# Every fourth weight chunk of a decoder-layer kernel sent as two transfers, of 120 and of 8 rows

## The chip, the cores and the metric

The kernel runs as one program on the 8 cores of one Trainium2 chip. The metric is the device time in microseconds of the slowest core, lower is better. Only cores 0, 2, 4 and 6 have work; on the other four every engine's block is skipped by a test on the core's number. A time is a median over runs of the same kernel.

## The reference, cut to what matters

One decoder layer is computed for 256 prompt positions with 16 learned tokens ahead of them, and for 8 sequences that decode one token each. All is float32.

```python
z   = rms_norm(x, g1) @ w_in              # D=2048 -> q 1024, k 256, v 256, and three conv parts of 1024
a   = banded attention with sinks and a relative bias (window 128)
c   = gb * conv3(gc * hc)
h   = x + rms_norm(concat(a, c) @ w_out, g2)
y   = h + rms_norm((silu(n @ w_gate) * (n @ w_up)) @ w_down, g4)   # n = rms_norm(h, g3), D_FF = 5632
```

Outputs are y for prompt and decode tokens and the new key, value and convolution caches. What matters for the change: every weight matrix is read once from HBM by each working core, and multiplied with few tokens (64 prompt tokens, 2 decode tokens and 2 tokens of overlap for each core, and 128 earlier ones for keys and values alone).

## The kernel before, in words

Each of the four working cores takes 64 of the 256 prompt tokens and 2 of the 8 decode tokens through the whole layer, with all weights. No data passes between cores.

The weights are cut on the host into 192 chunks, in the order of their use: 8 chunks for q, 4 for k and v, 8 each for the three convolution parts, 16 for the output projection, 96 for gate and up in three pairs of sets, and 44 for down. A chunk is 128 rows (one for each SBUF partition) of 2048 float32, so 8 KB a row and 1 MB in all; the 32 chunks of the last gate and up pair (`NARROW`, chunks 116 to 147) are 128 rows of 1536 float32, 6 KB a row and 768 KB. In HBM each chunk is contiguous.

SBUF holds a ring of `RING` = 13 slots (line 74). SyncE's block (lines 294 to 313) sends one transfer a chunk, on its own DMA queue, in order: line 306 for the narrow chunks and line 308 for the others. Ahead of chunk c, from the 14th on, it waits at line 303 until TensorE has used chunk c - 13. The current tokens `x_q` come ahead of chunk 0 (line 297), the earlier ones ahead of chunk 2 (line 300), and the last result goes out at line 311. Each slot has a semaphore `landed[c % RING]`, to which a transfer adds 16 when it has landed. TensorE waits for it at line 552, for 16 times the number of chunks that this slot has had.

TensorE then multiplies the chunk with 3 groups of 32 tokens (7 groups for k and v): the 128x32 operand is the weight of the array, the chunk's columns stream, and four such products stand side by side in the array's quarters (lines 553 to 571; line 565 for k and v, line 570 for all others). Each float32 product is two matmul instructions, so an ordinary wide chunk of the later sets is 24 instructions of 512 columns at line 570, and a chunk of the early sets 48 of 256 columns. The last of them adds one to `chunk_used` (line 574). Between chunks stand, at fixed chunk numbers, the small products of attention, transposes (line 491) and sums of squares (line 536). After the output projection TensorE waits for the norm that VectorE (lines 861, 864) and ScalarE (line 465) compute; after the down projection VectorE writes `y_sb` (line 882).

The queues: SyncE's carries the chunks, ScalarE's one transfer of constants at the start, GpSimd's the small inputs, caches and bias rows in the first part of the run. Nothing else is ordered against the chunks.

Of the kernel before, what the change touches and what calls it, by code (L numbers as in the profile page):

```python
# [13 lines left out]
P = 128  # L14
# [56 lines left out]
NARROW = [c for c in range(CHUNKS) if WIDTH[SET_OF[c]] * QUADS * PER[SET_OF[c]] < SLOT]  # L71
WIDE = [c for c in range(CHUNKS) if c not in NARROW]
H_TILE = [sum(FF_WIDTHS[:i]) * QUADS // P for i in range(len(FF_WIDTHS) + 1)]
RING = 13

V_PRE_MIX, V_CONV = 0, KT
NVEC = V_CONV + TAPS * CT
# [8 lines left out]
def build_program(nc, x_in, weights, narrow, cache_k, cache_v, state, rel_bias, sinks, sinks_dec,  # L86
                  key_mask, constants, gains, onehot, y_q, kv_rows, u_rows, k_cache, v_cache, bias_rows):
    with ExitStack() as ctx:
        def sem(name):
            return ctx.enter_context(nc.semaphore(name))  # L90

        def place(name, shape, start, dt=F32):

            size = 4
            for s in shape[1:]:
                size *= s
            end = start + -(-size // 32) * 32
            assert end <= nc.sbuf_usable_end, (name, end)
            return nc.alloc_sbuf_tensor_at(name, shape, dt, offset=start), end

        e = -(-nc.sbuf_base // 32) * 32

        ring, e = place("ring", [P, RING, SLOT], e)
        const, e = place("const", [P, NCONST], e)
# [69 lines left out]

        landed = [sem(f"landed{i}") for i in range(RING)]
        chunk_used, early_done = sem("chunk_used"), sem("early_done")
# [87 lines left out]
        def working(engine):  # L264

            return engine.If(engine.partition_id() % STEP == 0) if STEP > 1 else nullcontext()  # L266
# [27 lines left out]
        @block.sync  # L294
        def _(sp):
            with working(sp):
                sp.dma_start(x_q[:, 0:3], x_in[:, 0:3]).then_inc(x_in_own, 16)
                for c in range(CHUNKS):
                    if c == 2:
                        sp.dma_start(x_q[:, 3:GROUPS], x_in[:, 3:GROUPS]).then_inc(x_in_prev, 16)  # L300
                    if c >= RING:

                        sp.wait_ge(chunk_used, c - RING + 1)
                    if c in NARROW:
                        n = WIDTH[SET_OF[c]] * QUADS
                        sp.dma_start(ring[:, c % RING, 0:n], narrow[NARROW.index(c)]).then_inc(landed[c % RING], 16)
                    else:
                        sp.dma_start(ring[:, c % RING], weights[WIDE.index(c)]).then_inc(landed[c % RING], 16)
                for g in OWNS:
                    sp.wait_ge(y_ready, g + 1)  # L310
                    sp.dma_start(y_q[:, g], y_sb[:, g]).then_inc(y_stored, 16)
                sp.wait_ge(stored, 16 * 4)
                sp.wait_ge(y_stored, 16 * 3)
# [174 lines left out]
        def _(pe):  # L488
# [49 lines left out]
            with working(pe):  # L538
# [8 lines left out]
                for c in range(CHUNKS):  # L547
                    s_ = SET_OF[c]
                    n, last = WIDTH[s_], DEPTH[s_] - 1
                    shared = s_ < S_OUT  # L550
                    groups = (A, B, C) + (PREVS if s_ == S_KV else ())
                    pe.wait_ge(landed[c % RING], 16 * (c // RING + 1))
                    for i in range(PER[s_]):
                        k = (c - FIRST[s_]) * PER[s_] + i
                        for g in groups:
# [122 lines left out]
                    if c == E_PVD:  # L678
# [3 lines left out]
                        for values, probs in ((vc, pd_t), (v_new, pd_own)):  # L682
                            for i in range(NS):
                                for g in range(KVH):
# [3 lines left out]
                                    of = slice((i * KVH + g) * GROUP, (i * KVH + g) * GROUP + GROUP)  # L688
# [307 lines left out]
```

## Time and profile before

| | us |
|---|---|
| three runs | 577.20, 580.86, 585.29 |
| their median | 580.86 |
| span of the profiled execution, slowest core (4) | 583.4 |
| spans of the other working cores in it (0, 2, 6) | 562.4, 564.5, 571.2 |
| TensorE busy on core 4 | 537.8 |

No other time of the profiled execution is given; its span runs from the first to the last instruction of the core and stands beside the runs' times. The page is that of core 4. A busy time is the sum over an engine's instructions; a wait is put down to what ended it; the DMA share is the mean over the core's 16 DMA engines.

### The profile page before, as it was taken

What the parts mean: (1) busy time and instruction counts of PE and PEld (TensorE: products, weight loads), DVE (VectorE), ACT (ScalarE), POOL (GpSimd) and SP (SyncE); (2) the same over time, 40 slices, a digit from 0 to 9 for tenths busy, and PEclk for the clock granted to TensorE, in tenths of its full rate; (3) what the DMA queues carried; (4) which work ended last, traced back from release to release, by engine and by line L of the source; (5) the groups of instructions that cost most, each with busy time, mean ns of one, the idle gap of its engine ahead of it and who ended that gap; (6) DMA issues with size and microseconds to landing.
All of it is one profiled execution on the core that took longest, in us unless ns stands there. A gap on an engine that the chain in (4) does not pass through costs nothing.

```text
span 583.4 us, 12083 instructions; the slowest of 8 cores (6.8 to 583.4 us)
## 1 busy us (share of the span) xinstructions
PE 537.8 (92%) x5751; PEld 201.7 (35%) x5751; DVE 50.2 (9%) x96; ACT 48.9 (8%) x125; POOL 15.0 (3%) x27
## 2 busy tenths in 40 slices
PE   4699999999999699699999999999999999975995
PEld 3263355656322232122333333344443333311221
DVE  1030015212000400010010010010101000000002
ACT  3110015100100410010000010010100100000001
POOL 3000300000000000000000000000000000000000
PEclk9799999999999799899999999999999999998899
DMA  7999999899989888689999999999999999986501
GB/s 289 415 420 346 391 410 392 298 315 353 336 316 335 319 271 333 225 324 398 416 418 422 420 420 384 326 315 379 406 420 421 421 421 412 407 268 215 217 28 61
DMA packets 29616, 199.51 MB, mean 342 GB/s; under 512 B 3515, under 2 KB 3725, under 8 KB 8960
## 3 DMA queue, kind: packets, MB, share of 16 engines
q1 hardware_dynamic: 28368, 195.57, 87.0%
q0 software_dynamic: 1056, 2.96, 1.4%
q8 instruction: 45, 0.74, 0.5%
q10 hardware_dynamic: 144, 0.22, 0.1%
q14 instruction: 3, 0.02, 0.0%
HBM read 197.24 MB, written 1.50 MB: 341 GB/s over the span
## 4 chain that ended last, share of the span: by engine, by line
PE 73%; DMA 24%; DVE 1%; ACT 1%; SPq 1%; issue 0%; DVEq 0%
PE ps L570 64%; DMA ring<-in_weights 24%; PE ps L565 5%; PE ps L491 2%; DVE hp L861 0%; DVE hpg L864 0%; PE ps L665 0%; PE ps L649 0%; PE ps L654 0%; ACT h_op L481 0%; PE ps L628 0%; SPq L266 0%; DVE y_sb L882 0%; DVE zg L761 0%; ACT junk L374 0%
## 5 line engine op out<-in xcount | busy, mean ns | idle before, releaser
L570 PE MATMUL ps<-ring,xf 128*32 128x512 f32 (+1 forms) x2304 | 232.5, 565 | 7.4 <-DMA ring<-in_weights 6.6
L570 PEld LDWEIGHTS ps<-ring,xf 128*32 128x32 f32 x2304 | 74.7, 111 | 162.8 <-issue 145.8
L570 PE MATMUL ps<-ring,h_op 128*32 128x512 f32 x1056 | 119.0, 610 | 10.8 <-DMA ring<-in_weights 10.8
L570 PE MATMUL ps<-ring,xt 128*32 128x256 f32 x1536 | 89.4, 389 | 6.3 <-DMA ring<-in_weights 6.3
L570 PEld LDWEIGHTS ps<-ring,h_op 128*32 128x32 f32 x1056 | 34.0, 112 | 94.6 <-issue 73.2
L570 PEld LDWEIGHTS ps<-ring,xt 128*32 128x32 f32 x1536 | 49.5, 112 | 42.0 <-DMA ring<-in_weights 7.2
L570 PE MATMUL ps<-ring,mix 128*32 128x512 f32 x384 | 42.0, 593 | 1.1 <-DMA ring<-in_weights 1.1
L565 PE MATMUL ps<-ring,xt 128*32 128x512 f32 x224 | 27.8, 594 | 0.0
L570 PEld LDWEIGHTS ps<-ring,mix 128*32 128x32 f32 x384 | 12.0, 110 | 29.8 <-issue 22.2
L761 DVE TENSOR_TENSOR zg<-ps,gain 128x512 f32<-128x512 f32 x6 | 4.0, 687 | 166.3 <-PE ps L570 166.2
L374 ACT ACTIVATE junk<-ps 128x512 f32<-128x512 f32 x6 | 3.6, 597 | 160.0 <-PE ps L570 157.8
L869 DVE SCALAR_TENSOR_TENSOR gated<-ps,rstd,sig 128x512 f32<-128x512 f32 (+1 forms) x9 | 6.3, 706 | 117.8 <-ACT sig L478 117.4
L481 ACT ACTIVATE h_op<-ps 128x512 f32<-128x512 f32 (+1 forms) x9 | 4.7, 560 | 135.3 <-PE ps L491 135.3
L876 DVE SCALAR_TENSOR_TENSOR htok<-ps,rstd,gated 128x512 f32<-128x512 f32 (+1 forms) x9 | 6.4, 706 | 105.1 <-PE ps L570 104.6
L565 PEld LDWEIGHTS ps<-ring,xt 128*32 128x32 f32 x224 | 8.3, 110 | 18.2 <-issue 18.0
L478 ACT ACTIVATE sig<-ps,rstd 128x512 f32<-128x512 f32 (+1 forms) x9 | 5.9, 651 | 97.6 <-PE ps L570 97.4
L491 PE MATMUL ps<-const,x_q 128*128 128x128 f32 x28 | 4.8, 340 | 7.9 <-DMA const<-in_constants 7.9
L491 PEld LDWEIGHTS ps<-const,x_q 128*128 128x128 f32 x28 | 4.2, 177 | 8.3 <-DMA const<-in_constants 7.9
L766 DVE TENSOR_TENSOR xt<-ps,const 128x512 f32<-128x512 f32 x7 | 4.6, 686 | 28.2 <-PE ps L491 28.2
L491 PE MATMUL ps<-const,htok 128*128 128x128 f32 x33 | 4.8, 280 | 1.0 <-ACT h_op L481 1.0
L491 PE MATMUL ps<-const,hpg 128*128 128x128 f32 x12 | 3.3, 435 | 2.6 <-DVE hpg L864 2.6
L374 ACT ACTIVATE junk<-x_q 128x512 f32<-128x512 f32 x7 | 4.4, 630 | 8.8 <-DMA x_q<-in_x_in 8.7
(127 smaller groups left out, 118.3 us busy)
## 6 DMA issues: line engine op xcount, KB each, us to landing
ring<-in_weights SPq DMA_DIRECT2D x160, 1024.0 KB, 28.4
ring<-in_narrow SPq DMA_DIRECT2D x32, 768.0 KB, 13.8
x_q<-in_x_in SPq DMA_DIRECT2D x1, 1024.0 KB, 13.9
x_q<-in_x_in SPq DMA_DIRECT2D x1, 768.0 KB, 5.3
gain<-in_gains POOLq DMA_DIRECT2D x1, 768.0 KB, 14.1
bias<-bias_rows POOLq DMA_DIRECT2D x2, 384.0 KB, 9.4
out_y_q<-y_sb SPq DMA_DIRECT2D x3, 256.0 KB, 2.1
kc<-in_cache_k POOLq DMA_DIRECT2D x1, 256.0 KB, 7.3
```

Of the source, the lines that this page charges most:

```text
L374: nc.scalar.activation(junk[:], of, ACT.Square, accum_out=ss[:, at:at + 1]).then_inc(squared, 1)
L478: nc.scalar.activation(sig[:, g, 0:n], acc(S_FF + 2 * i, g), ACT.Sigmoid, scale=scale_of(N_HP, g)).then_inc(sig_ready, 1)
L481: nc.scalar.activation(by_tile(h_op[:, H_TILE[i]:H_TILE[i + 1], GN * g:GN * g + GN], n // P), by_quad(ps[:, H_BANK[g], 0:n], n // P), ACT. ...
L491: return nc.tensor.transpose(out, in_, ident[0:n, 0:n])
L565: mm = nc.tensor.matmul(acc(s_, g), operand(s_, g, k), ring[:, c % RING, at:at + 2 * KV], start=k == 0, stop=k == last)
L570: mm = nc.tensor.matmul(acc(s_, g)[GN * j:GN * j + GN], operand(s_, g, k), ring[:, c % RING, at:at + n], start=opens, stop=k == last, skip ...
L761: nc.vector.tensor_tensor(zg[:, g], acc(s_, g), gain[:, which], ALU.mult).then_inc(zg_ready, 1)
L766: return nc.vector.tensor_tensor(by_tile(xt[:, :, GN * g_at:GN * g_at + GN], SUBS), by_quad(ps[:, bank], SUBS), gains_.unsqueeze(3).broadc ...
L869: nc.vector.scalar_tensor_tensor(out=gated[:, g, 0:n], in0=acc(S_FF + 2 * i, g), scalar=scale_of(N_HP, g), in1=sig[:, g, 0:n], op0=ALU.mul ...
L876: nc.vector.scalar_tensor_tensor(out=htok[:, g, 0:n], in0=acc(S_FF + 2 * i + 1, g), scalar=scale_of(N_HP, g), in1=gated[:, g, 0:n], op0=AL ...
```

## The change

The count of chunks that each slot has had is replaced by a function, and where the chunk's number leaves 3 when divided by 4 (48 of the 192 chunks), SyncE sends two transfers in place of one: rows 0 to 119, then rows 120 to 127. Each adds 16 to the slot's semaphore, and TensorE waits for both. Bytes, order, ring and everything else stay.

```diff
 RING = 13
+SPARED, FIFTEEN = 4, 120
+
+def landed_by(c):
+    return 16 * sum(2 if i % SPARED == SPARED - 1 else 1 for i in range(c % RING, c + 1, RING))
...
                     if c in NARROW:
                         n = WIDTH[SET_OF[c]] * QUADS
-                        sp.dma_start(ring[:, c % RING, 0:n], narrow[NARROW.index(c)]).then_inc(landed[c % RING], 16)
+                        into, of = ring[:, c % RING, 0:n], narrow[NARROW.index(c)]
                     else:
-                        sp.dma_start(ring[:, c % RING], weights[WIDE.index(c)]).then_inc(landed[c % RING], 16)
+                        into, of = ring[:, c % RING], weights[WIDE.index(c)]
+                    if c % SPARED == SPARED - 1:
+                        sp.dma_start(into[0:FIFTEEN], of[0:FIFTEEN]).then_inc(landed[c % RING], 16)
+                        sp.dma_start(into[FIFTEEN:P], of[FIFTEEN:P]).then_inc(landed[c % RING], 16)
+                    else:
+                        sp.dma_start(into, of).then_inc(landed[c % RING], 16)
...
-                    pe.wait_ge(landed[c % RING], 16 * (c // RING + 1))
+                    pe.wait_ge(landed[c % RING], landed_by(c))
```

## Rows read from the trace of the kernel before

**Rows 1.** Page of core 4: busy time, and DMA in 40 slices of the span.
```profile
PE 537.8 (92%) x5751; PEld 201.7 (35%) x5751; DVE 50.2 (9%) x96; ACT 48.9 (8%) x125; POOL 15.0 (3%) x27
...
GB/s 289 415 420 346 391 410 392 298 315 353 336 316 335 319 271 333 225 324 398 416 418 422 420 420 384 326 315 379 406 420 421 421 421 412 407 268 215 217 28 61
```
**Rows 2.** Chain that ended last, core 4: start, length, what (us).
```profile
212.10 39.90 DMA ring<-in_weights
...
388.50 63.98 PE ps L570 x768
...
454.14 46.53 PE ps L570 x432
...
500.69 46.66 DMA ring<-in_weights
```
**Rows 3.** Waits of TensorE for weights, in the order core 4, 0, 0, 2, 2, 6: total us, times, longest.
```profile
PE ps L570 <- DMA ring<-in_weights: 24.8, 15, 5.7
...
PE ps L570 <- DMA ring<-in_weights: 5.9, 2, 5.6
PE ps L570 <- DMA ring<-in_narrow: 5.4, 5, 2.3
...
PE ps L570 <- DMA ring<-in_weights: 10.0, 4, 5.6
...
PE ps L570 <- DMA ring<-in_narrow: 3.3, 3, 1.7
...
PE ps L570 <- DMA ring<-in_weights: 17.4, 9, 5.4
```
**Rows 4.** Windows of core 4: stretch, length, busy PE/PEld/DVE/ACT/POOL, PE clock, DMA share, GB/s.
```profile
277.00:350.00 73.00, 72.66 (x676) 22.63 (x672) 4.51 (x6) 3.74 (x6) 0.00 (x0) 1.00 1.01 419
...
487.00:547.00 60.00, 49.62 (x416) 13.33 (x408) 0.00 (x0) 0.00 (x0) 0.00 (x0) 0.91 0.84 310
```
**Rows 5.** Timeline of TensorE, core 4, its end: start, length, count [idle before].
```profile
517.53 2.78 PE L570 MATMUL ps<-ring,h_op 128*32 128x512 f32 x24 [1.45 <-DMA ring<-in_weights]
522.49 4.48 PE L570 MATMUL ps<-ring,h_op 128*32 128x512 f32 x24 [2.18 <-DMA ring<-in_weights]
...
538.97 7.72 PE L570 MATMUL ps<-ring,h_op 128*32 128x512 f32 x48 [4.06 <-DMA ring<-in_weights]
547.39 28.58 PE L570 MATMUL ps<-ring,h_op 128*32 128x512 f32 x264 [0.70 <-DMA ring<-in_weights]
```
**Rows 6.** DMA of core 4 from 553 to 572 us, 40 slices, packets and queue.
```profile
GB/s 17 34 17 35 17 34 52 34 35 17 34 17 34 17 35 17 34 17 34 35 17 34 17 34 17 34 17 34 34 17 34 17 34 52 35 17 34 17 34 17
DMA packets 71, 0.53 MB, mean 28 GB/s; under 512 B 8, under 2 KB 8, under 8 KB 8
...
q1 hardware_dynamic: 69, 0.50, 6.2%
```
**Rows 7.** Chain that ended last, core 0: its last DMA piece and what follows.
```profile
409.64 29.96 DMA ring<-in_weights
...
439.64 7.93 PE ps L570 x72
...
449.24 105.76 PE ps L570 x984
```
**Rows 8.** The ring's transfers: time to landing on core 4, on core 0; issues on core 4.
```profile
DMA to landing us min/median/max: 8.0/26.5/46.7
...
DMA to landing us min/median/max: 4.1/8.0/33.4
...
L308 SPq DMA_DIRECT2D ring<-in_weights x160: 327/459/9325, 2.8 to 539.8; - x160
```
**Rows 9.** Waits of SyncE's queue, core 4: total us, times, longest.
```profile
SPq L308 <- PE ps L570: 283.2, 129, 7.0
SPq L306 <- PE ps L570: 61.3, 32, 3.7
```
**Rows 10.** Timeline of TensorE, core 4, its start.
```profile
22.91 8.05 PE L570 MATMUL ps<-ring,xt 128*32 128x256 f32 x96 [5.66 <-DMA ring<-in_weights]
```

## The prediction, made before the changed kernel was run

> **What bounds the kernel now.** I read the page first. TensorE is busy for 537.8 of 583.4 us, and in many slices the DMA moves 420 GB/s [rows 1]. Both look full, so the page alone does not say which is the bound; where the two meet does. The chain of waits tells more: its long pieces are TensorE's own products, but two DMA pieces, of 39.9 and 46.7 us, each one transfer from its issue to its landing [rows 2]. A 1 MB transfer does not need 47 us. So I compare the paces.
>
> TensorE's pace: 984 matmuls, 41 chunks of 24, in 105.76 us on core 0 without a wait [rows 7], 2.58 us a chunk; core 4 has 18 chunks in 46.53 us [rows 2], 2.59.
>
> The pace of the DMA comes from a stretch at the end that few would ask for. From 553 to 572 us the core moves 28 GB/s in steps of 17 and 34, with 6.2% of 16 engines' time, which is one engine of 16 [rows 6]. The queue has 69 packets there, 8 of them under 512 B (completions), so 61 rows of 8 KB in 19.0 us: 0.311 us a row, one behind another. A chunk is 128 rows, 8 for each of 16 engines: 8 x 0.311 = 2.49 us, or 421 GB/s for all, which is what the page shows when all work [rows 1, 4]. So one engine and 16 engines both reach 2.49 us a chunk, and TensorE needs 2.58: the DMA is 3.5% faster than its user and should never be waited for after the start.
>
> It is waited for all the same, and the last rows say by whom. In those 19 us only one engine still has work, with 7 to 8 chunks' worth of rows behind it that the other 15 have long delivered. A transfer has landed only when its last engine is through. **One DMA engine is late**, and everything waits for it. Three more views agree. From 487 to 547 us the mean DMA share is 0.84 while TensorE waits for weights [rows 4]: a DMA that is short for all would be at 1.01, as from 277 to 350 us. In that stretch TensorE starts chunks as they land, 6 of them from 517.53 to 547.39 us [rows 5], 4.98 us each (the first starts are some 5 us apart, of which two stand), so the late engine runs at half its pace, and I see no cause of its own in the code. And the time from issue to landing is 26.5 us in the median on core 4, 8.0 on core 0, with one queue and one load [rows 8]: the 18.5 us between are the late engine's arrears. They heal slowly, by 2.58 - 2.49 = 0.09 us a chunk, because this engine has as much work as the others. The ring's 13 slots are 13 x 2.58 = 33.5 us; less 8.0 us of ordinary latency, some 25 us of lateness are free, and every microsecond beyond is a wait of TensorE.
>
> What that costs: TensorE waits 24.8 us for weights on core 4, 5.7 of them once, at the start, while the ring fills [rows 3, 10]; 19.1 us are the late engine's. After a wait TensorE runs for a while at the lower of its two levels (1.2 of 2.4 GHz; 0.91 of full speed in the mean of that stretch [rows 4]), and groups of 24 matmuls take 4.48 in place of 2.78 us [rows 5]: two such groups at 1.70 us (one of them from an earlier wait of the same kind, in 212 to 252 us) and 48 in 7.72 in place of 5.36, so 5.8 us.
>
> **The change part by part.** 48 of 192 chunks (40 wide, 8 narrow) go out as 120 and 8 rows.
>
> *What is taken away.* 120 is 15 x 8, so I take it that 15 engines get 8 rows and the 16th none; the trace has no such transfer. By the Trainium skill ("DMA: Bandwidth & Descriptors", section "Why a DMA increments its semaphore by 16 and not by 1") a transfer uses the largest number up to 16 that divides its rows, and the lowest-numbered engines: 15 and then 8 of them, so that it is the last engine, number 15, that is spared. The spared engine loses 40 x 2.49 + 8 x 1.87 = 114.5 us of 458 us of work (a narrow row is three quarters of a wide one, 0.233 us). Its pace becomes 1.87 us a chunk against TensorE's 2.58: arrears heal by 0.71 us a chunk, 8 times as fast. Even at half pace it takes 3.73 us a chunk; over a disturbed stretch of 60 us it delivers 16 chunks where TensorE wants 23.3, and is 7.3 x 2.58 = 19 us behind at the end, under the 25 that the ring hides, if it begins with none.
>
> *Whether it is the late one.* No view names an engine. The Trainium skill (the same page, section "Latency and other measured facts") has the engines 7 and 15 as usually slower than the others. That one engine is slower agrees with the trace; which of the two it is decides the sign: with 15 the time is that of my forecast, with 7 that of the second rival. Without the page: the late engine is either the one left out by the 120 rows, or one of the 8 with an extra row, or one of the 7 between. I lean to the one left out, from the start times of single packets, which no view prints: when 15 idle engines start on a new chunk, they start in order within some 0.7 us, and where one is busy with arrears it is among the last of them that a start is missing. That decides the chances below, and no term of the sum.
>
> *What is added.* The 8 rows go to 8 engines, one each. These have 33 rows where they had 32: 33 x 0.311 / 4 = 2.57 us a chunk, still under 2.58. 48 extra rows (14.3 us of work) lie beside TensorE's work as long as the DMA is ahead of it; with that cover gone they would cost up to 14.3 us. The nearest row on the good side, core 0, has landings 8.0 us after issue in a ring of 33.5 [rows 8], so the cover is there: I take 0, except for chunk 3, which is needed while the ring still fills [rows 10], with 0.3 us. SyncE issues 48 more transfers at 0.33 to 0.46 us, 16 to 22 us, on a queue that waits 283.2 + 61.3 us for TensorE [rows 8, 9]: 0. Behind an issue stands only the next chunk, 12 ahead of its use. TensorE's wait is still one wait. A second completion for a chunk: both are behind the same data, 0.
>
> *The sum*, against the profiled execution's span: 583.4 - 19.1 - 5.8 + 0.3 = 558.8 us on core 4. The others, by the same sum of waits beyond the start, which is the longest of each core [rows 3]: core 0 562.4 - 5.4 = 557.0, core 2 564.5 - 4.4 - 3.3 = 556.8, core 6 571.2 - 12.0 = 559.2. Four cores with the same work agree within 2.4 us once the late engine is out, which supports the reading. The span is 2.5 us above the median of the runs, inside their own spread of 8 us, which I take to be this same engine; a floor without it needs no scaling. I forecast 558 us. What is late next is nothing until the first 8 engines' 2.57 us meet TensorE's 2.58.
>
> **The rivals.** *First, the spared engine is freed, but the cushion is thin.* The first 8 engines have 0.4% of reserve; each stall of theirs (slices at 384, 326, 315 GB/s in the middle [rows 1] may be such) is never made good, and the late engine's 19 us may meet 10 us of cushion instead of 25. That leaves some 9 us of waits and 3 us of slow clock: 570 us. For it: the narrow margin. Against: core 0's landings after 8 us.
>
> *Second, on the other side: the late engine is one of the 8 that get the extra row.* It then has 14.3 us more work, and heals by 0.01 in place of 0.09 us a chunk. From the point at which it is the last in the chain, near 500 us, what it has not healed since 252 us, some 100 chunks x 0.08 = 8 us, is added, and 14 us if nothing absorbs it: 583.4 + 11 = 594 us. For it: nothing in the profile names the engine. Against: the bursts above.
>
> *Third, the change doesn't do what it says for this engine*: the late one is among the 7 with unchanged work, or it is not the same one in each stretch. Then the 48 rows are lost among the rest: 583 us, no change. Against: in the last 19 us it is one engine without a break.
>
> *Fourth, the 120 rows go to fewer engines*, 8 with 15 rows each: these have 24 + 16 = 40 rows in 4 chunks, 3.11 us a chunk, 0.53 over TensorE's pace, 192 x 0.53 less the ring: some 660 us. The only row for it is that no such transfer is in the trace.
>
> **How the numbers follow.** Forecast 0.70 (its own range 551 to 565), first rival 0.12, second 0.09, third 0.08, fourth 0.01. A measurement of this kernel tells about 2% from no change, 11.6 us: faster is below 569.2, slower above 592.5. Faster: 0.70 and half of the first rival, 0.76; same: the other half and the third, 0.14; slower: second and fourth, 0.10. The range leaves out the second to fourth cases and the edges: 550 to 576 us.
>
> **What would show it right or wrong.** Right: TensorE's waits for weights fall to the one at the start, about 6 us on every working core; the four spans stand within 5 us; the chain has no DMA piece of 30 us or more after 100 us; the median time to landing on the slowest core is near 10 us; at the end no stretch of 26 GB/s is left; the issues are 240 in place of 192, and SyncE's waits stay over 250 us. Waits in the last 100 us at a full DMA share would speak for the first rival, a single engine's stretch at the end longer than before for the second, the same length for the third. A span of the slowest core over 569 us makes the forecast wrong.

## The result, and the profile after

The changed kernel takes 820.8 us in the median of 6 runs, the kernel before beside it 584.9: a ratio of 1.408, with a 95% interval of 1.397 to 1.419. The forecast was 558. Executions come in a faster and a slower state: a time given here is the median of all runs, while a ratio and its interval compare the fast runs alone, so a ratio can differ from the quotient of two times. The profiled execution of the changed kernel has a span of 821.4 us on its slowest core, 6, and 816.9, 793.0 and 780.2 on cores 0, 2 and 4, so all four working cores lose.

The page of core 6 after the change, busy time, DMA by slice and packets, and the last of these lines for before, core 4; its others are [rows 1].

```profile
PE 583.7 (71%) x5751; PEld 192.6 (23%) x5751; DVE 50.2 (6%) x96; ACT 48.9 (6%) x125; POOL 15.0 (2%) x27
...
DMA  8999999999999999999999999999999999999951
GB/s 328 279 275 271 284 235 246 255 254 244 242 251 245 240 240 245 250 243 243 256 239 241 237 227 225 235 238 249 263 243 244 239 244 248 245 239 254 262 148 69
DMA packets 29953, 199.52 MB, mean 243 GB/s; under 512 B 3851, under 2 KB 4061, under 8 KB 9296
...
DMA packets 29616, 199.51 MB, mean 342 GB/s; under 512 B 3515, under 2 KB 3725, under 8 KB 8960
```

Two rows to hold together: the DMA is busy throughout, and most slices are near 245 GB/s, where the full ones of before were near 420 (the means over the spans are 243 and 342). The same bytes go out in 821 us because the 8 KB rows take longer, not because there are gaps. The durations of single packets, which no view prints but the trace holds, say the same: from 300 to 400 us an 8 KB row takes 0.55 us on core 6 in the median, and 0.31 on the four cores of before. The small packets say how the split transfers were spread: on the page of before 3515 were under 512 B, now 3851. The 336 more are 7 for each of the 48 split chunks, and 15 + 8 completions in place of 16 are 7. So that step held: the count is the one of 15 engines for the 120 rows and 8 for the 8 rows.

TensorE's waits for weights on core 6, which answer to [rows 3]:

```profile
PE ps L582 <- DMA ring<-in_weights: 188.3, 121, 8.3
PE ps L582 <- DMA ring<-in_narrow: 28.3, 22, 3.6
```

The waits of SyncE's queue on core 6, which answer to [rows 9]:

```profile
SPq L320 <- PE ps L582: 169.1, 73, 6.8
SPq L317 <- PE ps L582: 142.7, 39, 10.2
```

And the first long DMA pieces of its chain, which answer to [rows 2]:

```profile
9.85 39.93 DMA ring<-in_weights
...
97.06 42.49 DMA ring<-in_weights
...
143.44 42.71 DMA ring<-in_weights
```

TensorE waited 24.8 us for weights on the worst core before, now 216.6, and 143 times. SyncE still waits for TensorE, so the time between its issues is not the limit. From 97 us on the chain is DMA but for short pieces.

Where it starts is to be seen in the DMA view from 15 to 47 us, 40 slices of 0.8 us, on core 6 after the change:

```profile
GB/s 355 424 407 422 422 397 433 243 215 184 195 225 215 225 215 266 379 389 389 410 440 420 420 389 236 205 215 205 195 205 246 195 328 266 358 379 387 382 389 399
DMA packets 1519, 10.13 MB, mean 317 GB/s; under 512 B 225, under 2 KB 257, under 8 KB 385
```

The same stretch of the kernel before, core 4:

```profile
GB/s 404 373 415 417 417 410 417 415 430 430 410 440 410 420 420 420 430 410 451 399 420 430 420 410 410 430 410 420 440 410 440 389 451 399 430 399 420 430 420 396
```

After the change there are two holes of 8 or 9 slices, some 7 us, at half the rate: chunks 3 and 7, the first two that are split. Between them the whole chunks 4 to 6 run at 379 to 440 GB/s. In the first hole (21 to 26.5 us) the rows take 0.63 us in the median, and not one of them under 0.35. From 300 to 332 us this pattern is gone: but for a slice or two nothing comes back to 420.

```profile
GB/s 236 205 287 195 225 236 256 215 266 225 205 236 225 236 256 328 420 215 184 276 297 205 205 287 215 225 246 276 205 266 236 215 236 225 215 266 348 338 205 266
```

So there are two questions: why a split chunk runs at half the rate, and why later the whole chunks do too, though three of four are sent as before. TensorE's starts give the pace: 10 chunks from 652.57 to 695.84 us, 4.33 us for each, split or whole, where they were 2.58 us apart before. Its timeline, core 6:

```profile
652.57 2.78 PE L582 MATMUL ps<-ring,h_op 128*32 128x512 f32 x24 [1.85 <-DMA ring<-in_weights]
...
695.84 2.78 PE L582 MATMUL ps<-ring,h_op 128*32 128x512 f32 x24 [1.39 <-DMA ring<-in_weights]
```

### The profile page after: what moved, and what is told of

It is laid out like the page before. It is cut to its first block, busy times and chain, and to the rows that moved or that the text cites. A ratio compares the mean times of both kernels' runs of the same rounds, so it can differ in the third digit from the quotient of the medians.

```text
span 821.4 us, 12131 instructions; the slowest of 8 cores (6.8 to 821.4 us)
## 1 busy us (share of the span) xinstructions
PE 583.7 (71%) x5751; PEld 192.6 (23%) x5751; DVE 50.2 (6%) x96; ACT 48.9 (6%) x125; POOL 15.0 (2%) x27
## 4 chain that ended last, share of the span: by engine, by line
DMA 84%; PE 10%; SPq 5%; DVE 0%; issue 0%; ACT 0%; DVEq 0%
DMA ring<-in_weights 72%; DMA ring<-in_narrow 12%; PE ps L582 6%; PE ps L577 3%; SPq L317 2%; SPq L318 2%; SPq L320 1%; PE ps L640 0%; SPq L273 0%; DVE y_sb L894 0%; PE ps L503 0%; SPq L307 0%; DVE zg L773 0%; ACT junk L386 0%; DVEq L95 0%
## 5 line engine op out<-in xcount | busy, mean ns | idle before, releaser
L582 PE MATMUL ps<-ring,xf 128*32 128x512 f32 (+1 forms) x2304 | 260.8, 593 | 112.2 <-DMA ring<-in_weights 82.9
L582 PE MATMUL ps<-ring,h_op 128*32 128x512 f32 x1056 | 124.8, 610 | 55.5 <-DMA ring<-in_weights 55.5
L582 PEld LDWEIGHTS ps<-ring,xf 128*32 128x32 f32 x2304 | 69.7, 114 | 301.0 <-DMA ring<-in_weights 134.9
L582 PE MATMUL ps<-ring,xt 128*32 128x256 f32 x1536 | 94.5, 398 | 27.9 <-DMA ring<-in_weights 27.7
L582 PEld LDWEIGHTS ps<-ring,h_op 128*32 128x32 f32 x1056 | 30.8, 111 | 148.7 <-DMA ring<-in_weights 92.8
L582 PE MATMUL ps<-ring,mix 128*32 128x512 f32 x384 | 47.7, 634 | 22.2 <-DMA ring<-in_weights 22.2
```

The costliest lines, as they stand in the source:

```text
L582: mm = nc.tensor.matmul(acc(s_, g)[GN * j:GN * j + GN], operand(s_, g, k), ring[:, c % RING, at:at + n], start=opens, stop=k == last, skip ...
```

## The experiments

My theory after the result (A): DMA engines write SBUF through ports that each serve fixed partitions. In a transfer of 128 rows every engine has a port of its own. In one of 120 rows each of 15 engines has a run of 8 partitions, and two engines at a time are at the same port. The partitions and the port of an engine are in no view, so this can be tested by its consequences alone. The rivals: (B) the load is uneven, because 8 engines have an extra row and one has less, and (C) two transfers a chunk cost, by issue, completion or the wait for both. Each kernel ran beside the kernel before on the same chip.

**Two transfers of all 128 rows.** (e1) Each entry of the list names rows and columns.

```diff
+    if c % 4 == 3:
+        return [(slice(0, P), slice(0, n // 2)), (slice(0, P), slice(n // 2, n))]
...
+                    for rows, cols in pieces(c, n):
+                        sp.dma_start(into[rows, cols], of[rows, cols]).then_inc(landed[c % RING], 16)
```

> Every fourth chunk goes out as two transfers of all 128 rows, of the left and of the right half of the columns (4 KB a row each). Theory A (ports: inside SBUF, DMA writes go through a limited number of ports, each serving fixed partitions; a 128-row transfer gives each engine its own, the 120-row transfer lets two engines write through one at the same time): both transfers have the rows of a whole chunk, so no loss, 575 to 600 us. Theory B (load: the 15-engine and 8-engine transfers are uneven): no loss either, 575 to 600. Theory C (two transfers a chunk are what costs: issue on SyncE, completions, the wait for two): as slow as the change, 780 to 830 us.

589.3 us beside 585.9, ratio 1.013 (1.002 to 1.024). Theory C falls: as many transfers, issues and completions as in the change, and 1.3% where the change costs 41%. Two of its cores had spans of 553.9 and 555.5 us, which matters below.

**Halves of the rows.** (e2) The same helper, with this list of rows:

```diff
+    if c % 4 == 3:
+        return [(slice(a, b), slice(0, n)) for a, b in ((0, 64), (64, 128))]
```

> Every fourth chunk goes out as rows 0 to 63 and rows 64 to 127. 64 is 16 x 4, so all 16 engines have 4 rows of each half and the load stays even. Theory A: the engines' rows lie in runs of 4 partitions in one half of SBUF, two engines at each port, so packets of 8 KB in these chunks take some 0.62 in place of 0.31 us, and the whole run is slow like the change, over 700 us. Theory B (uneven load): as before, 575 to 600 us. Theory C: 780 to 830 us, as for the two column halves.

805.9 us, ratio 1.376 (1.355 to 1.397). Theory B falls: the load is even and all 16 engines take part (4283 small packets on the page, 768 or 48 x 16 more than before), and the loss is nearly that of the change. Core 2 has the same half rate in the first split chunk, and nearly the full rate behind it, by windows (the columns are those of [rows 4]):

```profile
21.00:27.00 6.00, 2.59 (x28) 1.22 (x32) 0.00 (x0) 0.00 (x0) 0.00 (x0) 0.55 0.99 197
27.00:33.00 6.00, 5.80 (x84) 3.23 (x77) 0.12 (x1) 0.00 (x0) 0.00 (x0) 0.88 1.00 399
300.00:500.00 200.00, 139.12 (x1152) 34.81 (x1156) 6.74 (x9) 5.81 (x9) 0.00 (x0) 0.97 1.01 251
```

The Trainium skill ("SBUF — State Buffer", section "Door 1: The DMA port swizzle") says why halves should be slow: partitions 0 to 63 reach only 8 of 16 ports, no more than 0 to 31 do, and 64 to 127 the other 8. The 197 GB/s of the row agree, against 422 in that stretch of the kernel before.

**The middle rows first.** (e6) By that map of the Trainium skill rows 32 to 95 reach all 16 ports, so a cut at other places should lose less, though it makes three transfers.

```diff
-        return [(slice(a, b), slice(0, n)) for a, b in ((0, 64), (64, 128))]
+        return [(slice(a, b), slice(0, n)) for a, b in ((32, 96), (0, 32), (96, 128))]
```

> Every fourth chunk goes out as rows 32 to 95, then 0 to 31, then 96 to 127: three transfers, all on 16 engines. Theory A: the first of them reaches all ports, one engine each, at full pace; the two of 32 rows have two engines at each port. Half of the rows of the chunk are slow in place of all, so some half of the loss of the halves 0 to 63 and 64 to 127: 640 to 730 us, under their time although there are three transfers. Theory B: 575 to 600 us. Theory C: slower than with two transfers, over 830 us.

682.9 us, ratio 1.164 (1.139 to 1.189): 97 us over before, where the halves lose 220. Three transfers are much faster than two, by the place of the cuts. That is what only theory A had forecast. Core 6 from 18 to 34 us, 40 slices of 0.4 us, has a hole of some 4 us in place of 7:

```profile
GB/s 456 410 425 399 384 445 405 425 471 410 328 246 164 266 225 205 266 287 266 348 328 369 451 410 430 389 451 451 410 451 369 430 410 430 451 430 430 348 410 287
```

Single packets are the sharpest test. The first split chunk begins near 20.5 us. Of the 8 KB rows that start from there to 22.0 us, 58 to 73 of 73 to 77 on each core take under 0.35 us with the middle rows first, and 0 to 3 of 29 to 44 with rows 0 to 63 first. Both are 64 neighbouring rows of one contiguous chunk over 16 engines, so a cause in the order of reading from HBM would have to hang on the row at which the transfer starts.

**Which of the two transfers.** (e8) From the 14th chunk on the 8-row transfer is left out.

```diff
+    if c % 4 == 3:
+        return [(slice(0, FIFTEEN), slice(0, n))] + [(slice(FIFTEEN, P), slice(0, n))] * (c < RING)
```

> As the change, but the 8-row transfer is left out from the 14th chunk on: the products of those 8 weight rows of every fourth chunk use what an earlier chunk left in the slot. Theory A: nearly all of the loss is that of the 120 rows, whose 15 engines have runs of 8 partitions, two engines at a port; the tail's 8 packets at two ports cost some 1.2 us a split chunk. 740 to 800 us. Theory B (uneven load, the extra row): the extra row is gone, so at or below the time of before, 555 to 590 us.

792.3 us, ratio 1.356 (1.343 to 1.370). Without any extra row and with less to load it still loses 209 of the change's 236 us: it is the 120 rows on 15 engines. That two of the 15 are at one port at a time stays argued: no run changes which engine takes which of these rows.

**One split chunk alone.** (e4) The condition is `c == 99`.

> Only chunk 99 goes out as 120 and 8 rows. Theory A1 (the loss is that of the split chunk, by engines that meet at a port, and ends with it): the packets of 8 KB take some 0.6 us for 4 to 8 us and are back at 0.31 at once; time as before, 575 to 595 us. Theory A2 (a split changes something that lasts, such as which engine serves which rows of the later whole chunks): the DMA stays under 300 GB/s from there to the end, over 640 us.

584.6 us from two runs (577.5 and 591.8) beside 583.2. Windows of core 6, ahead of the split chunk, at it, and behind it:

```profile
282.00:294.00 12.00, 11.66 (x112) 4.16 (x108) 2.26 (x3) 1.53 (x3) 0.00 (x0) 1.00 0.99 384
294.00:302.00 8.00, 8.00 (x80) 2.38 (x76) 0.00 (x0) 0.16 (x1) 0.00 (x0) 1.00 1.02 214
302.00:320.00 18.00, 18.00 (x172) 5.46 (x168) 0.00 (x0) 0.00 (x0) 0.00 (x0) 1.00 1.01 416
```

8 us at 214 GB/s, and 416 behind: nothing lasts (A1 of the expectation), and TensorE is busy all the while, so one split chunk is hidden by the ring.

**A quarter of the dose.** (e7) The condition is `c % 16 == 15`, 12 split chunks.

> 12 in place of 48 chunks are split, every sixteenth. If the loss is 5 us of DMA for each split chunk, 12 x 5 = 60 us of DMA time, of which TensorE's slower pace takes back 0.09 us a chunk, some 17 us: about 43 us, less what the ring hides, so 590 to 630 us. If sparing the 16th engine were worth anything where it is the late one, this would be the best dose: then under 575 us.

605.0 us beside 583.2, ratio 1.037 (1.028 to 1.046): 22 us for 12 chunks, 1.8 each; the change loses 236 for 48, 4.9 each. A quarter of the dose has a tenth of the loss, and no gain for the slowest core. The cores differ: in the medians of their spans core 0 goes from 567.7 to 603.2 us and is now the slowest, while core 2, the slowest before, goes from 581.4 to 576.8.

**The same dose in one block.** (e9) The condition is `76 <= c < 124`: 48 chunks, 8 of them narrow, as many as in the change.

> The same number of split chunks as in the change (48, of which 8 narrow), but one behind another, chunks 76 to 123, and none elsewhere. Theory A with mixing (engines that have drifted apart are on split and on whole chunks at one time, so packets of whole chunks meet others at a port too): without whole chunks between them the loss is only that of the split chunks themselves, 48 x (some 6.2 - 2.58) = 170 us less some 25 that the ring hides, 700 to 750 us, clearly under the change. Theory A without mixing (each split chunk costs its 5 us wherever it stands): 800 to 830 us, as the change.

655.3 us, ratio 1.123 (1.112 to 1.134): 72 us lost in place of 236, and under the 700 to 750 that I had set. Windows of core 2, inside the block and behind it:

```profile
300.00:450.00 150.00, 116.11 (x892) 30.25 (x888) 4.50 (x6) 3.75 (x6) 0.00 (x0) 0.89 0.95 216
490.00:600.00 110.00, 109.66 (x1161) 38.16 (x1157) 3.71 (x6) 4.59 (x8) 0.00 (x0) 1.00 1.01 417
```

On this core, the slowest, a split chunk in the block is at 216 GB/s, about the half rate of the first one in the change, and behind it 417 come back. I had charged some 6.2 us for each; 216 GB/s are 4.9. On core 4 it is less still: from 300 to 400 us it moves 290 GB/s, its median 8 KB row takes 0.42 us where core 2 has 0.57, and its span is 601.9 us. What the block lacks is whole chunks next to split ones. With one split chunk in four, half rate for those alone would be (3 x 2.49 + 4.98) / 4 = 3.1 us a chunk; the change has 4.33. The whole chunks pay as well, when they are mixed.

**Halves in one block.** (e10) The same block with rows 0 to 63 and 64 to 127.

> Chunks 76 to 123, one behind another, go out as rows 0 to 63 and 64 to 127, all others whole. If two engines share a port for every packet of these, each takes twice 0.311 us and a wide chunk 16 x 0.311 = 4.98 us, a narrow one 3.73, against TensorE's 2.58 and 1.94: 40 x 2.40 + 8 x 1.79 = 110 us, less some 25 that the ring hides, so 650 to 690 us; far under the 805.9 of as many halves spread over the run. If the spread were no matter, 806 us again.

680.8 us, ratio 1.141 (1.129 to 1.154), as forecast, against 806 for as many halves spread out. That every packet of such a chunk takes twice its time is not what the cores show. Windows of core 0 and of core 6:

```profile
300.00:400.00 100.00, 61.63 (x532) 15.76 (x524) 4.50 (x6) 3.75 (x6) 0.00 (x0) 1.00 1.02 226
...
290.00:400.00 110.00, 94.94 (x848) 25.84 (x841) 4.51 (x6) 5.43 (x9) 0.00 (x0) 1.00 1.02 323
```

Both have all engines busy on the same rows of the same kernel. From 300 to 400 us the median row takes 0.59 us on core 0 and 0.39 on core 6, whose span is 594.9 us against 674.8. So the total was right on the slowest core only. I read it as a price that depends on how the engines stand to one another; no run here tests that inside a block.

**Engines kept together.** The theory of mixing: in the change the engines drift up to the ring's 13 chunks apart, one is on a split chunk while another is on a whole one, and the rows of whole chunks then meet others at a port too. So I took the drift away: (e11) is the change and (e12) the kernel before, both with

```diff
+                    if c >= 2:
+                        sp.wait_ge(landed[(c - 2) % RING], landed_by(c - 2))
```

> The change, but SyncE sends chunk c only when chunk c - 2 has landed, so no engine can be more than two chunks ahead of another. Mixing theory (the loss of the whole chunks comes from engines that have drifted up to 13 chunks apart, some on split and some on whole chunks): whole chunks regain most of their pace; 3 x 2.6 + some 6 = 14 us for 4 chunks in place of 17.6, 650 to 740 us, faster than the change although a wait is added. If the loss is fixed to each split chunk, or comes from anything but the drift: no faster than the change, 820 us or more.

> The kernel before with the same limit of two chunks: what the limit alone costs. The late engine's stalls are no longer hidden by the ring, but the other engines wait too, so nothing is caught up: 590 to 680 us. The difference to the change under the same limit is what the 48 split chunks cost without drift: 48 x some 2.5 to 4 us = 120 us or less.

With the limit the change takes 761.1 us (ratio 1.304, 1.292 to 1.317) and the kernel before 671.4 (1.138, 1.124 to 1.153). A wait was added and the change became 60 us faster; 761 is above the 650 to 740 that I had set, and the limit itself costs 80 to 90 us. Windows of core 0 with the limit, the change and then the kernel before, against 242 GB/s on core 6 of the change without it:

```profile
300.00:500.00 200.00, 158.80 (x1336) 44.18 (x1328) 9.01 (x12) 7.06 (x12) 0.00 (x0) 0.93 0.93 274
...
300.00:500.00 200.00, 168.59 (x1674) 51.75 (x1670) 8.61 (x12) 7.17 (x12) 0.00 (x0) 1.00 0.88 319
```

The traces show both halves of the theory. The drift: between the first and the last of the 16 completions of a whole chunk lie 32.0 to 33.6 us in the change (the medians of the four cores), seven to eight chunks of 4.33 us, and 1.7 to 1.8 with the limit. The late engine is not the reason: already from the first to the 15th completion it is 13.9 to 32.0 us, where the kernel before has 1.7 to 2.3. The whole chunks: here are the median durations in us of the 8 KB rows that start from 300 to 400 us, and the share of them under 0.35 us.

```
                    core 0       core 2       core 4       core 6
change              0.56  1%     0.55  7%     0.53 19%     0.55  7%
change, limit       0.32 58%     0.31 58%     0.31 58%     0.32 59%
before, limit       0.31 84%     0.31 83%     0.31 83%     0.31 84%
```

Three rows in four belong to whole chunks. Without the limit few of them keep their 0.31 us; with it most do. So that drift slows the whole chunks is shown, by this table, this pair of times and the block; that they meet at a port, at which and when, is argued.

How much of the loss is which can only be estimated. Between the two kernels with the limit, 48 split chunks cost 90 us by the times and (1.304 - 1.138) x 581.6 = 97 by the ratios, some 2 us each, near the price of the small dose and of the block (72 us). If the limit costs both kernels the same, some 90 to 97 of the 236 us are the split chunks' own and some 140 come with the drift.

**Which engine is the late one.** (e3) The kernel before, with two small transfers behind every twelfth chunk on the same queue, of 15 rows and of 8 rows.

```diff
+                    if c % PROBED == PROBED - 1:
+                        i = c // PROBED
+                        sp.dma_start(probe[0:15, i], of[0:15, 0:PROBE]).then_inc(probe_15[i], 16)
+                        sp.dma_start(probe[0:8, PROBES + i], of[0:8, 0:PROBE]).then_inc(probe_8[i], 16)
```

> The kernel before with 16 pairs of small transfers on SyncE's queue, one pair behind every twelfth chunk, into a tile of their own: one of 15 rows and one of 8 rows, 16 bytes a row, with semaphores of their own. They stand behind the chunk on each engine that they use, so they land with the latest of their engines. If the late engine is the one that 120 rows leave out, both pairs land with the chunk's 15th completion, 10 to 30 us ahead of its 16th. If it is one of the first 8, both land with or behind the 16th. If it is one of the other 7, the one of 15 rows is late and the one of 8 early. Time 575 to 600 us.

580.6 us in two runs beside 585.9. Time to landing, of the 15-row probes and then of the chunks; first core 0:

```profile
DMA to landing us min/median/max: 9.2/20.5/36.8
...
DMA to landing us min/median/max: 7.8/21.3/40.6
```

And core 2:

```profile
DMA to landing us min/median/max: 3.9/8.1/25.2
...
DMA to landing us min/median/max: 7.8/27.4/42.8
```

On core 0 the probes are as late as the chunks, on core 2 they are not: there the first 15 engines are in time and the one left out is late. The 8-row probes are not in a view; their completions, from the semaphores' times in the same trace, in us (for each chunk the 15th and the 16th completion, then the last completion of each probe):

```
core 0, chunk  95:  290.0  306.5 | 15 rows 306.6 | 8 rows 306.8
core 2, chunk  95:  306.8  322.7 | 15 rows 307.0 | 8 rows 307.2
core 4, chunk  95:  290.7  309.4 | 15 rows 309.6 | 8 rows 309.8
core 4, chunk 167:  478.1  494.7 | 15 rows 478.3 | 8 rows 478.5
core 6, chunk  95:  287.7  288.0 | 15 rows 288.1 | 8 rows 288.1
```

If the probes use the same engines as the transfers of 120 and of 8 rows, then on core 0 the late engine is one of the first 8, on core 2 the one left out, and on core 4 it is one of the first 8 and later the last one. On core 6 none is late, and its span is 554.6 us.

## Why the prediction was wrong

**The step that failed** is the price of what is added: "These have 33 rows where they had 32: 33 x 0.311 / 4 = 2.57 us a chunk". I priced the new transfers by the number of rows of the most loaded engine and kept 0.311 us a row, which I had measured in transfers of 128 rows alone, and in a stretch where only one engine was at work. That the row's own time depends on which rows the transfer names, and on what the other engines send at that time, was not among the unknowns, so neither a term nor a bound stood for it. The runs put some 0.6 us in its place for the rows of the first split chunk (medians of 0.61 to 0.63 us on the four cores from 21 to 26.5 us), and 0.53 to 0.56 in the median of all rows from 300 to 400 us, whole chunks included: 4.33 us a chunk and not 2.57. With the slow rows in the split chunks alone the same sum gives (24 x 0.311 + 9 x 0.6) / 4 = 3.2 us a chunk, over TensorE's 2.58, so the term that I took as 0 fails already there. The 0.3 us that I had charged for chunk 3 was the same mistake in small: some 7 us at half rate lose 3 to 4.

**The bound on the unknown operation was too narrow.** The trace had no transfer of 120 rows, and I said so; then I bounded it by how the rows divide, with a rival for fewer engines (about 660 us), and gave that 1 in 100. The completions show that they divide as I had assumed. Neither that nor any other rival held the time; none of them had a mechanism by which the whole chunks too become slow, which is by the estimate above the larger part (some 140 of 236 us). A form that no row shows can change the rate of all that shares the resource with it, and here the resource had 3.5% to spare. By the section of the Trainium skill on SBUF's ports cited above, the rate of a transfer depends on the ports that its rows reach; the sum had weighed only how many engines a transfer uses.

**What bounds the kernel before** was read rightly, and the runs bear it out: cores on which no chunk's last completion comes more than 7.7 us after the one before it take 553.9, 555.5 and 554.6 us (e1, e3), where the sum of waits had given 556.8 to 559.2 for four cores. (That sum leaves out 0.3 us of waits on core 0, and has the term for the slow clock on core 4 alone; neither matters for the miss.) The 2.49 us a chunk for one engine, the two paces and the late engine's arrears all stand. In e3 the late engine is some 16 us behind at chunk 95 while the other 15 deliver.

**Which engine is late**: I leaned to the one that the 120 rows leave out. The probes show that engine on core 2, one of the first 8 on core 0, both in turn on core 4. The second and third rival's doubt was the better view. So even at no price the change would, by this, have helped some cores and loaded the late engine of others, and the metric is the slowest; that 12 split chunks cost core 0 some 35 us and core 2 none fits it, but was not tested further. The Trainium skill has the engines 7 and 15 as usually slower than the others ("DMA: Bandwidth & Descriptors", section "Latency and other measured facts"); one of the first 8 and the last is what the probes found, though 8 rows cannot tell 7 from 0.

**No cost for SyncE, the issues, the second completion and the wait**: nearly right, by e1: 1.3% (0.2 to 2.4%) for all of them together.

**The cushion** was real for a small dose: one split chunk is hidden altogether, 12 cost 22 us. The check that I had set ("a span of the slowest core over 569 us makes the forecast wrong") came out at 821.4.

No version faster than the kernel before was found; what would gain, some 27 us, is to be rid of one engine's stalls, and none of the cuts by rows tried here does that without making the rest slower.

## What to carry to other kernels

A DMA's time per row is not a constant that one transfer hands to another: here it depended on the set of rows named, not on their number, and on what the other engines sent at that time. Before a 128-row transfer is cut by rows, measure the cut form once, alone and among the others. Cut by columns if a cut is needed; here that cost 1.3% and the cut by rows 38 to 41%. When a queue is within a few per cent of its user, bound the price of a new kind of transfer by what it can do to every other one in flight, not only by its own work.

## What the runs showed of the hardware

- A split chunk among whole ones runs at half the rate with every engine busy (197 to 214 GB/s against 416 to 422), whether the rows are cut 120 + 8 or 64 + 64: its 8 KB rows take some 0.6 us in place of 0.31. Many of them one behind another run at 214 to 330 GB/s, differently on each core; cut as 32 to 95, 0 to 31 and 96 to 127, 48 of them spread through the run cost 97 in place of 220 to 236 us, and the 64 middle rows keep their 0.31 us.
- Spread through the run, 48 split chunks slow the whole ones as well, to 4.33 us for each, while the engines are 32 us apart; in one block the loss is 72 us, with at most two chunks in flight 90 to 97 us over the kernel with the same limit. 12 spread out cost 22 us, so the loss grows faster than the dose.
- One DMA engine of a core can fall 16 to 30 us behind the other 15 on the same queue (e3, core 2, chunk 59: 15th completion at 191.8, 16th at 219.5 us), not on every core and not always the same one.
- Keeping at most two chunks in flight costs the kernel before 80 to 90 us (ratio 1.138; 671.4 against 581.6 us).
